# Attention scores of two groups of heads, made in pairs and in turns

**Profiler page.** The page is one execution under the profiler, slowest core; times in us unless marked ns, Lnnn a source line. Parts: engine busy times, 40 slices in busy tenths (PEclk is TensorE's granted clock), DMA queues, the critical chain, the costliest instruction groups (busy, mean ns, idle before and its releaser), DMA issues.

```text
span 1855.2 us, 27918 instructions
## 1 busy us (share of the span) xinstructions
PE 1839.8 (99%) x10929; PEld 1611.5 (87%) x10929; DVE 1315.5 (71%) x1734; ACT 1042.7 (56%) x1503; POOL 216.4 (12%) x263
## 2 busy tenths in 40 slices
PE   8999999999999999999999999999999999999998
PEld 7888899898888888889998988888888888888887
DVE  6766758776766776676687677666887667787665
ACT  5655545665655565555466566555765545666543
POOL 1010102010100011001021000002201111301110
PEclk9999999999999999999999999999999999999999
DMA  9586654264665567766344446654546554635551
GB/s 317 193 292 195 175 173 136 92 201 151 204 205 182 182 204 232 242 170 225 126 137 147 160 141 223 204 179 162 188 137 207 198 185 166 227 118 189 183 200 72
DMA packets 229988, 339.48 MB, mean 183 GB/s; under 512 B 22294, under 2 KB 178080, under 8 KB 229856
## 3 DMA queue, kind: packets, MB, share of 16 engines
q1 hardware_dynamic: 222128, 308.43, 50.2%
q0 software_dynamic: 7728, 29.26, 4.7%
HBM read 336.62 MB, written 1.05 MB: 182 GB/s over the span
## 4 chain that ended last, share of the span: by engine, by line
PE 95%; DVE 3%; ACT 1%; DMA 0%; POOL 0%; issue 0%; SPq 0%; DVEq 0%; ACTq 0%
PE ps L1701 92%; PE ps L1706 3%; DVE wlo L1110 1%; DVE region L1118 0%; ACT region L695 0%; DMA raw<-ffn_w_gate 0%; DVE xn L1110 0%; DVE mlo L1110 0%; DVE ahl L1110 0%; ACT whi L695 0%; DVE xs L1118 0%; DVE hlo L1110 0%; ACT ahl L695 0%; ACT sm L695 0%; ACT mhi L695 0%
## 5 line engine op out<-in xcount | busy, mean ns | idle before, releaser
L1110 DVE TENSOR_TENSOR wlo<-raw,whi 128x1024 fp32r<-128x1024 f32 (+2 forms) x458 | 560.2, 1223 | 174.2 <-ACT whi L695 137.8
L695 ACT ACTIVATE whi<-raw 128x1024 fp32r<-128x1024 f32 (+2 forms) x458 | 482.6, 1054 | 63.8 <-PE ps L1701 15.3
L1701 PE MATMUL ps<-ahl,whi 128*128 128x512 f32 (+1 forms) x1920 | 433.5, 353 | 0.3
L1701 PEld LDWEIGHTS ps<-ahl,whi 128*128 128x128 f32 x1920 | 331.2, 190 | 43.1 <-DVE hlo L1110 0.9
L695 ACT ACTIVATE region<-ps 128x512 f32<-128x512 f32 (+2 forms) x260 | 150.3, 578 | 331.6 <-PE ps L1701 250.6
L1701 PE MATMUL ps<-whi,ahl 128*128 128x512 f32 (+2 forms) x1120 | 301.6, 347 | 1.8 <-DVE ahl L1110 1.4
L1701 PE MATMUL ps<-ahl,wlo 128*128 128x256 f32 x1568 | 269.0, 282 | 0.0
L1701 PEld LDWEIGHTS ps<-ahl,wlo 128*128 128x128 f32 x1568 | 233.3, 191 | 11.9
L1701 PEld LDWEIGHTS ps<-whi,ahl 128*128 128x128 f32 x1120 | 196.2, 189 | 27.8 <-DVE ahl L1110 3.4
L1110 DVE TENSOR_TENSOR mlo<-raw,mhi 128x1024 fp32r<-128x1024 f32 x130 | 160.8, 1237 | 48.7 <-ACT mhi L695 39.6
L1701 PE MATMUL ps<-wlo,ahl 128*128 128x512 f32 (+2 forms) x560 | 190.6, 340 | 0.0
(11 more groups left out here) (168 smaller groups left out, 2383.8 us busy)
## 6 DMA issues: line engine op xcount, KB each, us to landing
raw<-w_ff SPq DMA_DIRECT2D x64, 1024.0 KB, 5.4
raw<-ffn_w_up SPq DMA_DIRECT2D x44, 1024.0 KB, 5.6
raw<-ffn_w_down SPq DMA_DIRECT2D x44, 1024.0 KB, 4.9
raw<-ffn_w_gate SPq DMA_DIRECT2D x43, 1024.0 KB, 5.3
raw<-w_in SPq DMA_DIRECT2D x38, 1024.0 KB, 6.1
raw<-w_out SPq DMA_DIRECT2D x16, 1024.0 KB, 4.8
raw<-xa_wk SPq DMA_DIRECT2D x8, 1024.0 KB, 5.2
raw<-xa_wv SPq DMA_DIRECT2D x8, 1024.0 KB, 5.0
```

The costliest lines, as they stand in the source:

```text
L695: e.activation(o, i, f, **kw).then_inc(*act.did(*names))
L1110: e.tensor_tensor(o, a, b, op).then_inc(*dve.did(*names))
L1701: m = e.matmul(o, l, r, start=start, stop=stop)
```

**Starting point.**

- median of 3 runs: 1857.2 us (1857.17 to 1857.23)
- profiled execution: 1856.97 us
- span of its trace: 1855.2 us
- TensorE (PE) busy: 1839.8 us, 99%
- VectorE (DVE) busy: 1315.5 us, 71%
- ScalarE (ACT) busy: 1042.7 us, 56%
- chain that ended last: PE 95%, DVE 3%, ACT 1%

**Task.**

```python
s_c = jnp.einsum('bqgrd,bngd->bgrqn', qi, kc) * scale      # compressed: 15 keys
p_c = masked_softmax(s_c - slopes * distance, mask)
s_s = jnp.einsum('bqgrd,bqgmd->bqgrm', qi, ks) * scale     # selected
p_s = masked_softmax(s_s - slopes * dist_s, dist_s >= 0)
s_w = jnp.einsum('bqgrd,bkgd->bqgrk', qi, kw) * scale      # window
p_w = masked_softmax(s_w - slopes * dist_w, mask_w)
o = gs[0] * o_c + gs[1] * o_s + gs[2] * o_w
```

**Patch.** The units are put in the order tile, branch, group, so that units 2k and 2k + 1 are the two groups of one tile and branch. The scores of units 2 and 3, 4 and 5, 6 and 7 are made together, with the heads of the two groups in turns; those of units 0 and 1 are still made one by one. The eight heads' compressed scores go in turns between the groups as well. The score banks are chosen by group, which names the same banks as before.

```diff
-        HUNITS = [(m, g, br) for m in range(2) for g in range(2) for br in range(2)]
+        HUNITS = [(m, g, br) for m in range(2) for br in range(2) for g in range(2)]
...
-                    for h in range(8):
+                    for h in (0, 4, 1, 5, 2, 6, 3, 7):
                         r = slice(0, 64) if h < 4 else slice(64, 128)
                         mm(PS[:, 4 + h // 4, (h % 4) * 16:(h % 4) * 16 + 15], qT[r, h % 4, m * 128:(m + 1) * 128], kcT[r, 0:15], True, True,
                            *([("cmp_scores", l, m)] if h == 7 else []))
...
-                def scores(u):
-                    m, g, br = HUNITS[u]
-                    w, b = 128 * (m + 1), 4 + 2 * (u % 2)
-                    if u >= 2:
-                        q.wait_ge(*dve.at("h_shift", l, u - 2, 3))
-                    elif u == 1:
-                        q.wait_ge(*dve.at("ret_centred", l))
+                def scores(*units):
+
+                    for u in units:
+                        if u >= 2:
+                            q.wait_ge(*dve.at("h_shift", l, u - 2, 3))
+                        elif u == 1:
+                            q.wait_ge(*dve.at("ret_centred", l))
                     for i in range(4):
-                        mm(PS[:, b + i // 2, (i % 2) * 256:(i % 2) * 256 + w], qT[g * 64:g * 64 + 64, i, m * 128:(m + 1) * 128],
-                           kvv[g * 64:g * 64 + 64, 2 * br, 0:w], True, True, *([("h_scores", l, u)] if i == 3 else []))
+                        for u in units:
+                            m, g, br = HUNITS[u]
+                            w, b = 128 * (m + 1), 4 + 2 * g
+                            mm(PS[:, b + i // 2, (i % 2) * 256:(i % 2) * 256 + w], qT[g * 64:g * 64 + 64, i, m * 128:(m + 1) * 128],
+                               kvv[g * 64:g * 64 + 64, 2 * br, 0:w], True, True, *([("h_scores", l, u)] if i == 3 else []))
...
                 for u, (m, g, br) in enumerate(HUNITS):
                     o = u % 2
-                    if u < 7:
-                        scores(u + 1)
+                    if u == 0:
+                        scores(1)
+                    if u in (1, 3, 5):
+                        scores(u + 1, u + 2)
```

**Estimate beforehand.** TensorE was taken to bound the kernel; 9.8 us from units 2 to 7 and 2.2 from the compressed scores made 12.0 us saved, less 1.5 us for VectorE, giving 1846.7 us, range 1843.5 to 1851.0.

**Effect.** About level: a run takes 0.3% less time than it did.

The changed kernel takes 1851.47 us (median of 7 runs, 1850.92 to 1852.68) against 1857.17 us of the kernel before (7 runs); the ratio is 0.997, with an interval of 0.996 to 0.998. That is 5.7 us less, where 10.5 us less had been forecast; the time lies 0.5 us above the forecast range. The profiled execution took 1852.51 us, with a span of 1850.7 us.

The account below looks back on a forecast made before the run.

Parts of the forecast that it names:

- That TensorE bounds the kernel: Whole kernel: TensorE is busy for 99% of the span, makes 95% of the last-ending chain and never idles at the changed instructions.
- What the turns save: Score products, paired and compressed: alternating the halves of the rows nearly halves the time per product, 12.0 us in sum.
- the 9.8 forecast: Units 2 to 7 of the hybrid stages: alternation saves 1.1 us and 3.7 us per layer, 9.8 us for two layers.
- the compressed scores 1.8 for 2.2: Compressed scores, 64 instructions in 6.1 us: they fall to between 1.4 and 3.0 us, say 2.2.
- the pairs' own waits: Hybrid stage, before each pair: the shift of the unit directly before ends early enough, 302.97 against near 307.7 us for the first.
- The deduction of 1.5 us: Hybrid stage: 1.5 us taken off the saving for places where VectorE, nearly saturated, cannot follow TensorE.

**Why the prediction was wrong.**

**The main cause: once TensorE is faster, it runs into VectorE, which with ScalarE's exponentials between sets the pace from unit to unit, and at one place into ScalarE.** The score products became 12.1 us shorter, and only 5.7 us of it came through. In a hybrid stage in which the clock held, the pairs saved 5.15 us of products and 2.11 us showed; the waits for VectorE took 1.57 us and the one for ScalarE 1.27. With VectorE relieved of most of its low-part work in those stages (the low part of a weight made for 128 of each 1024 columns, in the kernel before and in the changed one alike), the same change was worth 8.1 us (1856.8 to 1848.71 us), though one fall of TensorE's clock still took 1.58 us of it in the profiled run. In the stage where the clock held, 3.91 us then showed: all of the 5.15 us but for one stop of 1.28 us on ScalarE.

**That TensorE bounds the kernel: right for the kernel before, wrong in these stages for the one after.** Before, TensorE had no idle time in the stage, and the chain of waits there was TensorE alone. After the change, the chain runs for 24 us (298.4 to 322.4) without a piece of TensorE. That a chain is all TensorE doesn't tell how far behind it the next chain lies; the margins do.

**What the turns save: right.** It was taken from the sparse stages, which already alternated; 12.0 us were forecast and 12.1 measured. That the total is so close is in part luck: the pairs gave 10.3 us for the 9.8 forecast, the compressed scores 1.8 for 2.2. The Trainium skill, TensorEngine Tiling (Array Packing), under Key Properties, says that tiles of the array work independently, so weight loads and products of different tiles run in parallel. This case agrees: 16 instructions in turns took 2.00 us, where 8 of one half took 1.99.

**That the pairs' own waits, for VectorE's shift (its adding of the bias) of the unit just before, are met: right.** No stop stands before any pair.

**The deduction of 1.5 us for places where VectorE cannot follow TensorE: this step failed.** What was lost was 6.4 us (12.1 less 5.7), and in a stage 1.27 of 3.04 us of it on ScalarE. Only the new waits at the pairs had been checked, not the old waits from whose front the odd units' scores were taken away. Before the change, unit 3's scores gave VectorE time to weight unit 1's values, which ended 0.21 us before TensorE needed them; unit 7's scores gave ScalarE time to copy memory piece 11, which ended 0.60 us before TensorE needed it. Both margins stood in the trace of before. TensorE now came to the first wait 1.2 us sooner, by the first pair's saving, and to the second 2 us sooner after unit 5's turning, with unit 7's scores gone from in between; so they became stops of 1.1 and 1.3 us in each of the two stages.

**What the stops cost by themselves.** Moving VectorE's weighting ahead of the next unit's bias and maxima took the first one away and raised a stage's gain from 2.1 to 2.9 us where the clock held. Moving ScalarE's copy ahead of unit 6's exponentials took the second one away, and a stage's gain stayed at 2.1 us, as TensorE's lead (by how much it starts a product earlier than before) was then lost in smaller waits at the stage's end. With both moved the kernel took 1849.11 us, 2.4 us less than the changed kernel. With the pairs kept, but their heads not in turns, it took 1856.1 us, and the 1.3 us stop was still there, that of 1.1 us halved. So VectorE's load is not the whole account: the stop on ScalarE stayed with a slower TensorE and with a lighter VectorE alike. What its removal is worth with a lighter VectorE was not tried.

The Trainium skill, TensorEngine Tiling (Array Packing), under PSUM Bottleneck, says that tiling makes TensorE faster but not the emptying of its banks, which may become the limit after a fourfold speedup. This case agrees on the first half: VectorE's shift of a 128-column unit, which empties the score banks, took 1.25 us before and after. Here the scores became only about twice as fast, and the limit was the whole chain around the shift.

**TensorE's clock: not in the prediction.** After the stop of 1.3 us the granted clock fell to its lower level in one of the two stages of the profiled run, for some 3.5 us, and that cost 1.58 us of lead.

**What to carry to other kernels.**

Where work is moved out of a stretch of the bottleneck engine, look up every wait behind its old place, and read in the trace of before by how much what it waits for came early: a margin of 0.2 us pays for 0.2 us. An engine that is 99% busy can have another right behind it, and a saving is worth only the distance to that one; relieve the second engine first, or along with it. A removed stop is worth nothing if the next wait catches the same lead, so compare how far ahead the engine is at the end of the stage, not the stop.

**What the runs showed of the hardware.**

- Stops of TensorE of 1.28 to 1.32 us were followed by half the granted clock in 3 of 8 cases: in one of two stages each of the changed kernel, of the one without turns and of the one with the lighter VectorE, in neither stage of the one with the weighting moved. Stops of 1.1 us were followed by it in none of 4. Each fall cost about 1.6 us of lead. The changed kernels without a stop of 1.3 us had times within 0.55 us. With it, the times of the changed kernel spread over 1.8 us, of the one without turns over 1.6 and of the one with the weighting moved over 3.7, while those of the one with the lighter VectorE stayed within 0.34 us.
- Two groups of score products on different halves of the rows overlap even when not in turns: 16 instructions, group after group, took 2.96 us, in turns 2.00 us, and as two units apart 2 x 1.99 us.
